# Stage ends without semaphore clears, later key transposes, up weights over freed rows, and three output products inside the recurrence's last item

**Profile.** One profiled execution on the slowest core, in us unless ns is written; L12 is line 12 of the kernel. 1 busy time (PEld: TensorE's weight loads), 2 busy tenths in 40 slices (PEclk: granted clock), 3 DMA queues, 4 the chain that ended last, 5 costly groups with the idle time before them and its releaser, 6 DMA issues.

```text
span 3285.5 us, 53359 instructions; the slowest of 8 cores (3237.4 to 3285.5 us)
## 1 busy us (share of the span) xinstructions
PE 2844.8 (87%) x17976; PEld 1470.7 (45%) x17976; DVE 1532.7 (47%) x2625; ACT 1300.6 (40%) x2913; POOL 329.4 (10%) x345
## 2 busy tenths in 40 slices
PE   2666777888999999989997999597779999999999
PEld 1444333334555555545553555243334444444444
DVE  2467787997433333324443444234513343434345
ACT  2456777943545454534443444214511111111110
POOL 2211111000000000012222222100010000000000
PEclk9898999999999999999998999799989999999999
DMA  9333221545663636344119110773074444444433
GB/s 183 116 97 97 78 78 45 104 103 135 143 150 101 145 102 149 93 85 93 55 56 155 57 55 30 187 151 65 1 103 82 73 78 77 75 80 71 84 67 113
DMA packets 176212, 312.93 MB, mean 95 GB/s; under 512 B 21456, under 2 KB 120912, under 8 KB 169040
## 3 DMA queue, kind: packets, MB, share of 16 engines
q0 software_dynamic: 115648, 118.14, 24.8%
q1 hardware_dynamic: 60304, 191.39, 18.0%
HBM read 398.27 MB, written 29.36 MB: 130 GB/s over the span
## 4 chain that ended last, share of the span: by engine, by line
PE 66%; ACT 11%; DVE 10%; issue 6%; DMA 3%; POOLq 2%; another core or an unknown queue 1%; ACTq 0%; DVEq 0%; SPq 0%; POOL 0%
PE ps L213 44%; PE ps L828 11%; PE fr_lg L520 3%; DVE A L1366 2%; ACT R L626 2%; PE fr_sm L532 2%; POOLq L95 2%; DVE Wh L268 2%; PE ps L878 2%; PE ps L865 2%; DMA Wh<-w_in 1%; DVE X L635 1%; DMA Wu<-w_up 1%; ACT X L573 1%
## 5 line engine op out<-in xcount | busy, mean ns | idle before, releaser
L213 PE MATMUL ps<-Wh,Wh 128*128 128x512 bf16 x3584 | 780.7, 380 | 22.3 <-SPq L102 19.6
L1960 DVE TENSOR_TENSOR hres<-ps,hres 128x512 f32<-128x512 f32 x512 | 353.4, 691 | 540.7 <-PE ps L213 475.3
L213 PEld LDWEIGHTS ps<-Wh,Wh 128*128 128x128 bf16 x3584 | 351.1, 98 | 446.7 <-issue 27.8
L828 PE MATMUL ps<-Wh,X 128*128 128x512 bf16 x2048 | 480.7, 381 | 6.8 <-DVE V L987 3.8
L1808 ACT ACTIVATE hx<-ps 128x512 f32<-128x512 f32 x128 | 76.4, 597 | 712.6 <-PE ps L213 712.6
L626 ACT ACTIVATE R<-fr_lg,absw 128x1024 bf16<-128x1024 f32 (+1 forms) x320 | 308.1, 1031 | 54.4 <-PE fr_lg L520 52.0
L213 PE MATMUL ps<-Wh,X 128*128 128x512 bf16 x1280 | 293.4, 383 | 30.4 <-DMA Wh<-w_in 20.5
L213 PE MATMUL ps<-X,Wh 128*128 128x128 bf16 (+1 forms) x2048 | 291.0, 299 | 18.4 <-ACT kk L1230 18.4
L828 PEld LDWEIGHTS ps<-Wh,X 128*128 128x128 bf16 x2048 | 191.5, 98 | 198.8 <-issue 11.1
L976 DVE TENSOR_TENSOR ptm<-ptb,maskT 128x512 bf16<-128x512 bf16 x288 | 122.1, 425 | 328.9 <-ACT ptb L922 317.8
L213 PE MATMUL ps<-Wh,Wu 128*128 128x512 bf16 x1024 | 226.5, 384 | 17.4 <-DMA Wu<-w_up 17.4
(11 more groups left out here) (228 smaller groups left out, 3129.7 us busy)
## 6 DMA issues: line engine op xcount, KB each, us to landing
X<-xnTs SPq DMA_DIRECT2D x48, 2048.0 KB, 10.5
QT<-xs SPq DMA_DIRECT2D x32, 1024.0 KB, 6.8
Wh<-w_down POOLq DMA_DIRECT2D x64, 512.0 KB, 8.9
Wh<-w_in POOLq DMA_DIRECT2D x10, 2048.0 KB, 32.8
xnTs<-xr SPq DMA_DIRECT2D x32, 512.0 KB, 7.1
Wh<-w_up POOLq DMA_DIRECT2D x8, 2048.0 KB, 22.0
Wu<-w_up POOLq DMA_DIRECT2D x7, 2048.0 KB, 22.6
xr<-xnTs SPq DMA_DIRECT2D x16, 512.0 KB, 6.9
```

The source lines that it names most:

```text
L213: i = pe.matmul(ps, lhs(c), rhs(c), start=(c == 0), stop=(c == n - 1))
L828: m = pe.matmul(KV[G % 2][:, :], x[:, G % 4, c, :], w[:, c, :], start=(c == 0), stop=(c == KC - 1))
L1960: dve.tensor_tensor(out=hres[:, qt, n * 512:(n + 1) * 512], in0=ps[3 + d % 3][:, :], in1=hres[:, qt, n * 512:(n + 1) * 512], op=ALU.add).t ...
```

**Timings so far.**

- median of 3 runs: 3289.82 us (3283.2 to 3555.52)
- the profiled execution's own time: 3287.07 us
- its span, slowest core (core 2): 3285.5 us
- spans of the 8 cores: 3237.4 to 3285.5 us
- TensorE busy: 2844.8 us, 87%
- VectorE, ScalarE, GpSimd busy: 1532.7, 1300.6, 329.4 us
- mean granted TensorE clock, core 2: 0.964

**Task.**

```python
def reference(x, mem, ...):
    h = x                                                      # (2, 4096, 2048)
    xn = rms_norm(h, norm_mix)
    proj = xn @ w_in                                           # 8272 columns
    y_h = hgrn2_group(hq, hf, hi, hg, lb, hgrn_onorm)          # S = diag(f) S + k v^T, o = S^T q
    y_a = dsa_group(aq, ak, av, iq, ik, iw, qnorm, knorm)      # indexer, top 256 keys, softmax
    h = h + concatenate([y_h, y_a]) @ w_out
    h = h + memory_cross_attention(rms_norm(h, norm_cross), rms_norm(mem, mem_norm), ...)
    h = h + square(relu(rms_norm(h, norm_mlp) @ w_up)) @ w_down   # 2048 -> 8192 -> 2048
    return h
```

**Modification.** Four parts. The stage end no longer clears anything: all engines wait for the five drains, and SyncE clears the old stage's semaphores later, inside the next stage. In the pairs the key transposes, and with them scores and output transposes, move one slot (half a tile) later. The first three products of the output projection run at the head of the recurrence's last item, from attention outputs that are loaded into another weight buffer; the tail then starts with the fourth, the banks are allocated for both stages, and the output weights of blocks 0 and 1 are issued two items later, those of block 3 ahead of those of block 2. The second block of up weights gets a buffer for the whole tail, in which the gain row and the normalised rows of the cross-attention live first, and it is issued, as one load, once the last of these rows is transposed.

```diff
     def barrier(dmas):
 ...
         for e in (pe, act, dve, pool, sp):
             e.drain().then_inc(stage_end, 1)
-        sp.wait_ge(stage_end, 5 * ends[0])
-        for s in held:
-            sp.sem_clear(s)
-            nc.release_semaphore(s)
-        held.clear()
-        sp.drain().then_inc(cleared, 1)
-        for e in (pe, act, dve, pool):
-            e.wait_ge(cleared, ends[0])
+        for e in (pe, act, dve, pool, sp):
+            e.wait_ge(stage_end, 5 * ends[0])
+        for s in cleared:
+            nc.release_semaphore(s)
+        cleared.clear()
+        retired.extend(held)
+        held.clear()
+
+    def clear_retired():
+        for s in retired:
+            sp.sem_clear(s)
+        cleared.extend(retired)
+        retired.clear()
 ...
-                at.setdefault(8 * P + 9 + q * 8 // cnt, []).append(n)
+                at.setdefault(8 * P + 10 + q * 8 // cnt, []).append(n)
-        kT_slot = {8 * B + 8: B for B in range(8 * NP)}
-        yT_slot = {8 * P + 22: P for P in range(8 * NP)}
-        yT_slot[SLOTS - 1] = yT_slot.pop(8 * (8 * NP - 1) + 22)
+        kT_slot = {8 * B + 9: B for B in range(8 * NP)}
+        yT_slot = {8 * P + 23: P for P in range(8 * NP - 1)}
+        yT_slot[SLOTS - 1] = 8 * NP - 1
 ...
# recurrence, SyncE
-            sp.wait_ge(q_pe, NI)
-            sp.dma_start(out=Wh[2][:, :, :], in_=yTs[:, :, 0:512]).then_inc(y_first, 16)
+            sp.wait_ge(v_pe, 4 * NI)
+            sp.dma_start(out=Wh[5][:, :, :], in_=yTs[:, :, 0:512]).then_inc(y_first, 16)
# recurrence, TensorE
+                if n == NI:
+                    pe.wait_ge(y_first, 16)
+                    pe.wait_ge(v_dve, 2 * NI)
+                    pe.wait_ge(v_act, 2 * NI)
+                    pe.wait_ge(sig, 4 * NI)
+                    pe.wait_ge(silu_g, NI)
+                    for k, bank in enumerate((VP, FP, GP)):
+                        if k < 2:
+                            pe.wait_ge(o_w[k], 16)
+                        proj(bank[:, :], lambda c: Wh[5][:, c, (k // 2) * 128:(k // 2 + 1) * 128], lambda c: Wh[k % 2][:, c, :]).then_inc(out_pe, 1)
                 if n:
                     pe_kT(n - 1)
# recurrence, GpSimd
-                if n == 7:
+                if n == 9:
                     wload(Wh[0][:, :, :], w_out, 0, 512, o_w[0])
                     wload(Wh[1][:, :, :], w_out, 512, 512, o_w[1])
-            pool.wait_ge(v_pe, 4 * NI)
-            wload(Wh[5][:, :, :], w_out, 1024, 512, o_w[2])
             pool.wait_ge(f_pe, 4 * NI)
             wload(Wh[4][:, :, :], w_out, 1536, 512, o_w[3])
+            pool.wait_ge(q_pe, NI)
+            wload(Wh[2][:, :, :], w_out, 1024, 512, o_w[2])
 ...
# tail
+        Wu1 = sb("Wu1", [128, KC, 512], BF16, es)
+        gx_b = Wu1[:, 0:8, :].rearrange("p c n -> p (c n)").bitcast(F32)
+        xnx = [Wu1[:, 8 + 4 * i:12 + 4 * i, :].rearrange("p c n -> p (c n)") for i in range(2)]
 ...
-            pool.wait_ge(T_pe, 2 * len(rows))
-            pool.wait_ge(wo_dve, 32)
-            wload(Wu[1][:, :, 0:256], w_up, 512, 256, wu_in[1])
-            wload(Wu[1][:, :, 256:512], w_up, 768, 256, wu1_half)
+            pool.wait_ge(T_pe, 2 * POS["x", 7] + 2)
+            pool.wait_ge(nst["x"], 8)
+            wload(Wu[1][:, :, :], w_up, 512, 512, wu_in[1])
 ...
         def run_pe_out():
             for k, (qt, n) in enumerate(OUT):
+                if k < 3:
+                    continue
```

More of the change, by code:

```diff
@@ L86, in build @@
     stage_end = nc.alloc_semaphore("stage_end")
-    cleared = nc.alloc_semaphore("stage_sems_cleared")
     ends = [0]
+    retired, cleared = [], []
     def barrier(dmas):
@@ L93, in barrier @@
             sp.wait_ge(s, v)
+        ends[0] += 1
         for e in (pe, act, dve, pool, sp):
             e.drain().then_inc(stage_end, 1)
-        ends[0] += 1
-        sp.wait_ge(stage_end, 5 * ends[0])
-        for s in held:
-            sp.sem_clear(s)
-            nc.release_semaphore(s)
-        held.clear()
-        sp.drain().then_inc(cleared, 1)
-        for e in (pe, act, dve, pool):
-            e.wait_ge(cleared, ends[0])
+        for e in (pe, act, dve, pool, sp):
[7 more added lines that the diff above has]
+        for s in retired:
+            sp.sem_clear(s)
+        cleared.extend(retired)
+        retired.clear()
     ones_sem = nc.alloc_semaphore("consts_ready")
@@ L808, in run_sp @@
                     sp.dma_start(out=xT[B % 2][:, :, :, :].rearrange("p j c t -> p j (c t)"), in_=xnTs[4 * (B % 8):4 * (B % 8) + 4].rearrange("j p f -> p j f")).then_inc(xn_in[B % 2], 16)
+                if B == 2:
+                    clear_retired()
                 if B >= 3:
@@ L1028, in build @@
     y_first = wsem("t_y_first")
+    PS, _ = banks(es_w2, 8, 0)
+    out_pe = wsem("t_out_pe")
     def stage_hgrn():
         es = contextlib.ExitStack()
-        (VP, FP, QP, GP, UP, OP), pt = banks(es, 6, 2)
+        (VP, FP, QP, GP, UP, OP), pt = PS[0:6], [PS[i][:, :].bitcast(BF16) for i in (6, 7)]
         SCP = QP
@@ L1094, in run_sp @@
                     sp.dma_start(out=xnT[n % 2][:, :, :, :].rearrange("p j c t -> p j (c t)"), in_=xnTs[4 * (n % 8):4 * (n % 8) + 4].rearrange("j p f -> p j f")).then_inc(xn_in[n % 2], 16)
+                if n == 3:
+                    clear_retired()
                 if n >= 4 and n % 2 == 0:
@@ L1448, in stage_tail @@
         es, es_c = contextlib.ExitStack(), contextlib.ExitStack()
-        ps, _ = banks(es, 8, 0)
-        PJ, S2, O2 = ps[0], (ps[1], ps[2]), (ps[3], ps[4])
+        ps = PS
+        PJ, S2, O2 = ps[4], (ps[1], ps[2]), (ps[3], ps[0])
+        OB = (ps[0], ps[1], ps[3], ps[2])
         pt = [ps[5][:, :].bitcast(BF16), ps[6][:, :].bitcast(BF16)]
@@ L1453, in stage_tail @@
         TXq, TXo = TX[:, 0:512], TX[:, 512:1024]
-        WOUT = [Wh[0], Wh[1], Wh[5], Wh[4]]
-        yT = [Wh[2], Wh[3]]
-        Wk, Wv, Wq = Wh[0], Wh[1], Wh[2]
+        WOUT = [Wh[0], Wh[1], Wh[2], Wh[4]]
+        yT = [Wh[5], Wh[3]]
+        Wk, Wv, Wq = Wh[0], Wh[1], Wh[5]
         Wo4 = Wh[3][:, :, :].rearrange("p (c a) n -> p c (a n)", c=4)
@@ L1461, in stage_tail @@
         memT = hx[:, :, :, :].rearrange("p a c t -> p (a c t)").rearrange("p (c t) -> p c t", c=KC)
-        gx_b = sb("gx_b", [128, D], F32, es_c)
+        Wu1 = sb("Wu1", [128, KC, 512], BF16, es)
+        gx_b = Wu1[:, 0:8, :].rearrange("p c n -> p (c n)").bitcast(F32)
         gxq_b, gxk_b = sb("gxq_b", [128, 128], F32, es_c), sb("gxk_b", [128, 128], F32, es_c)
-        xnx = [sb(f"xnx{i}", [128, D], BF16, es_c) for i in range(2)]
+        xnx = [Wu1[:, 8 + 4 * i:12 + 4 * i, :].rearrange("p c n -> p (c n)") for i in range(2)]
         xnm = ylast[:, :, :, :].rearrange("p a h t -> p (a h t)")
@@ L1480, in stage_tail @@
         y_in = [y_first, sem("t_y_second")]
-        wu1_half = wsem("m_wu1_second_half")
         x_in = [sem(f"t_x_in{i}") for i in range(8)]
         mem_in, g_in, gc_in, gm_in = sem("t_mem_in"), sem("t_gains_in"), sem("t_cross_gain_in"), sem("t_mlp_gain_in")
-        o_pe, o_dve = sem("t_out_pe"), sem("t_out_add")
+        o_pe, o_dve = out_pe, sem("t_out_add")
         nsq = {k: sem(f"t_rowsq_{k}") for k in "kxm"}
@@ L1507, in xn_of @@
         def xn_of(kind, t):
-            return xnm if kind == "m" else xnx[t % 2][:, :]
+            return xnm if kind == "m" else xnx[t % 2]
         def row_free(kind, t):
@@ L1533, in run_sp @@
                     sp.dma_start(out=mst[:, :], in_=memb[0:128, :]).then_inc(mem_in, 16)
-                    brow(gx_b[:, :], mem_norm[0:1, :], g_in)
+                    brow(gx_b, mem_norm[0:1, :], g_in)
                     brow(gxq_b[:, :], xqn[0:1, :], g_in)
@@ L1539, in run_sp @@
             sp.wait_ge(nst["k"], 2)
-            brow(gx_b[:, :], norm_cross[0:1, :], gc_in)
+            brow(gx_b, norm_cross[0:1, :], gc_in)
             sp.wait_ge(o_pe, 32)
@@ L1673, in pe_up @@
                 pe.wait_ge(wu_in[g % 2], 16 * (g // 2 + 1))
-            elif u == 10:
-                pe.wait_ge(wu1_half, 16)
             if u == 0:
@@ L1706, in run_pe_out @@
                     pe.wait_ge(o_dve, k - 3)
-                proj(ps[1 + k % 4][:, :], lambda c: yT[qt // 4][:, c, (qt % 4) * 128:(qt % 4 + 1) * 128],
+                proj(OB[k % 4][:, :], lambda c: yT[qt // 4][:, c, (qt % 4) * 128:(qt % 4 + 1) * 128],
                      lambda c: WOUT[n][:, c, :]).then_inc(o_pe, 1)
@@ L1905, in run_dve_out @@
                 dve.wait_ge(o_pe, k + 1)
-                dve.tensor_tensor(out=hres[:, qt, n * 512:(n + 1) * 512], in0=ps[1 + k % 4][:, :], in1=hres[:, qt, n * 512:(n + 1) * 512],
+                dve.tensor_tensor(out=hres[:, qt, n * 512:(n + 1) * 512], in0=OB[k % 4][:, :], in1=hres[:, qt, n * 512:(n + 1) * 512],
                                   op=ALU.add).then_inc(o_dve, 1)
@@ L1910, in run_dve_out @@
                     dve.wait_ge(mem_in, 16)
-                    dve_norm("k", 0, mst[:, :], gx_b[:, :])
+                    dve_norm("k", 0, mst[:, :], gx_b)
                 elif k == 12:
```

(10 more changed lines are left out.)

**Outcome.** Faster: a run takes 2.8% less time than it did.

The kernel after takes 3194.78 us (median of 4, 3193.68 to 3199.26) against 3288.52 us before: ratio 0.9722, 95% interval 0.9708 to 0.9735, 2.8% faster. The profiled execution took 3193.68 us; its cores span 3171.2 to 3192.1 us (before 3237.4 to 3285.5), on average 3182.8 (before 3263.8).

A forecast was written before the change was run, and what follows sets the result against it. The prediction took TensorE to bound the kernel almost everywhere, with gains where it stands still: 34 + 10 + 8 + 5 + 21 = 78 us off 3290, so 3212 us, range 3185 to 3242.

The forecast's parts named there:

- Key transposes: Attention pairs: 32 waits for normalised keys, 40.0 us, covered by eight more products half a tile later, except the last; 34 us.
- Gate weights in mid recurrence: Mid recurrence: gate product's 20.3 us wait shrinks as two output-weight loads come later; 10 us, anything from nothing to 18.
- Stage ends: Four stage ends: GpSimd's queue still holds the recurrence's end, but clears costing about 2.4 us there go; 8 us in all.
- Three products in the last item: Recurrence end: 10.4 us of products moved into waiting time, last item about 12 us later, late residual rows limit gain; 5 us.
- Up weights: First up products: 17.4 us wait for the second block goes by loading during cross-attention, slow products too; 21 us.
- The other side: Last item outlasts GpSimd's queue, gate load stays slow, next weight loads queue up: 3240 us; within 2% 0.34, slower 0.03.

**Why the prediction was right, and where its terms were off.**

The forecast was 3212 us (3185 to 3242), faster by 2.4%; measured 3194.78, faster by 2.8%. The direction and the places were right; the sum was 78 us where 93.7 came. Its terms missed both ways: the key transposes and the gate weights gave some 18 us more than forecast, the up weights alone some 8 us less (with an interval that reaches the forecast). That the sum is no further off is in part luck.

**The main cause.** The gain is idle time of TensorE before work that only had to be issued in another place: its busy time fell by 5.6 us alone. The largest part is the shift of the key transposes by half a tile: alone on the kernel before it takes 48 us off (34 to 62), and put back in the kernel after it costs 46 us (ratio 0.9863 against 0.9722). The others: output-weight loads two items later, 16 us alone and 15 us when put back; up weights early, 13 us (4 to 22) alone; stage ends without clears, some 9 us by the marks of the traces on the slowest core (2.5 up to the pairs, 1.1 at their end, 2.3 at the recurrence's, 3.0 at the kernel's), not tried alone; three products in the last item, 2 us by the traces and 9 us, from nothing to 18, by the ratio. That is 85 to 95 us, where 93.7 came by the medians and 91.4 by the ratio, within what the intervals leave.

**Key transposes, forecast 34 us: the term that was off most.** The prediction put one product half (1.9 us) in front of each transpose to cover a wait of 1.3 us, and expected the last wait, which has no products in front, to stay. The cover was right: of the 32 waits, 40.0 us in all, one of 0.3 us is left, and that is the last one, which had been 3.0 us. And a wait costs more than is listed: one that is listed with 1.25 us makes 1.41 us between starts, since a matmul is shown busy for 0.16 us after the next has started, which over 31 blocks is 5 us (an estimate). New waits take about as much back: on core 0, 4.8 us for token blocks (1.0 to 8.9 us by core) and 2.7 us instead of 0.2 for masked probabilities. The loads of token blocks took 21 and 24 us where they stand in the slowest core's chain, and a block now takes 18.7 us on average in the second pair of heads instead of 20.2; that this is why they come late is a reading, not tried. In all the stretch from the first to the last transpose is 40.2 us shorter on core 0. The Trainium skill, TensorE: Matmul & The Clock Gate, section "Wait — 56ns, not 53.3ns?", gives 215.7 ns from start to start for 512 columns at full clock; the trace agrees, 1.73 us for eight, while the rows show 1.89 us busy. The remaining 6 of the 46 us lie mostly behind the pairs: with the transposes back the cores take 1814.5 us on average from the first recurrence product to the end, against 1811.1, and the slowest core 1817.5 against 1810.7. What caused that stays open; the first product with the gate weights, in mid recurrence, waited at most 3.8 us there.

**Gate weights in mid recurrence, forecast 10 us, "anything from nothing to 18": mis-sized.** TensorE's first product with the gate weights had waited for their load, and the prediction took it that two output-weight loads fewer behind that load leave half of the wait. They leave none: 0 to 0.8 us on every core after, and the slowest core's recurrence is 21.7 us shorter. In time this part is worth 15 or 16 us. What the forecast did not look at is how the cores differ: before, they waited 6.9 to 24.1 us, and the three slowest cores were among those that waited 17.6 us and more. What varies between cores adds more to a metric of the slowest than its average. With the two loads put back, the recurrence and tail are 15.1 us longer on the slowest core and 8.4 us on average.

**Why those loads made the gate weights late** is half answered. That the two loads issued 11 us later do it is shown, by both edits, alone and in reverse. But they are issued behind the gate load, on the same queue. With the loads put back, the gate weights landed 47.9 to 53.7 us after their issue on the cores that had entered the recurrence 14 us later in their span than their neighbour (0 and 1, 2 and 3, ...), which waited 12.5 to 18.2 us, and after 38.3 to 39.6 us on the early ones, which waited 3.0 to 4.5 us; without them it was 31.0 to 36.3 us on early and late cores alike. If two neighbours start together, the early one's output-weight loads run just when the late one fetches its gate weights, and that speaks for bandwidth shared by two neighbours. But the traces count each core's time from its own start and do not place two cores against each other, and no run isolated it. The Trainium skill, HBM Reference, section "Specifications (TRN2)", gives one memory stack's bandwidth as shared by two cores (716 GB/s); no run here measures it. The Trainium skill, DMA: Bandwidth & Descriptors, section "Two DMAs through the same engine are not ordered", says that within one queue of one DMA engine descriptors start in order but are pipelined. The landings can't tell whether it is a core's own two loads or its neighbour's that take the time.

**Stage ends, forecast 8 us for clears: right, as far as the marks tell.** On the slowest core GpSimd's DMA queue still holds both stage ends, and TensorE follows 0.34 and 0.14 us behind it instead of 1.5 and 2.5 us. Not all clears moved into the next stage, though: the kernel after clears the front's semaphores in the pairs and the pairs' in the recurrence, and those of the recurrence and the tail not at all. So 2.3 and 3.0 of the 9 us stand where clears were left out, not moved.

**Three products in the last item, forecast 5 us: measured 2 to 3 us in the traces.** They delay the last item by 12.3 us, as forecast (about 12). That it still ends before GpSimd's queue held on the four longest cores only, where TensorE waits another 3.4 to 4.4 us for the queue. On the other four the item ends 0.7 to 1.9 us after the last weights have landed, and it holds the stage end itself; there the products had used up 11.2 to 11.7 us of waiting, as the kernel without them shows on its early cores. In the tail 2.7 of their 10.4 us are left (40.1 against 42.8 us to the memory transposes), because the products then wait 1.23 and 3.52 us for additions to residual rows, as forecast, and the first one runs slowly (16 matmuls in 5.50 us, against 3.46 at full clock).

**Up weights, forecast 21 us.** The slowest core gained 21.5 us there, but alone the part was worth 13 us (4 to 22): before, the wait was 17.4 us on the slowest core, but from none to 19.4 us over the eight, 7.5 on average.

**The other side.** The way to "not faster by 2%" that the prediction named began with the last item outlasting GpSimd's queue. On four of the eight cores that came about. It cost nothing in the metric, since these were the cores with the shorter spans, by 11.8 to 16.2 us against their neighbours; the rest of it, a gate load as slow as before, did not come.

**What to carry to other kernels.**

A wait of an engine in a pipelined stream costs more than the idle time shown: compare starts in two blocks, with and without it. Where a short wait recurs in every block, putting one more independent piece of work in front of it can be worth more than its waits add up to. With a metric of the slowest core, look at each wait core by core, in the forecast too; a bulk load that isn't needed soon belongs where no core is waiting for a needed one, and work moved ahead of a stage end pays only as far as its next input is there, and only as long as something else holds that stage end on every core.

**What the runs showed of the hardware.**

- Of each two neighbouring cores with the same work one was slower than the other in the profiled executions: by 26.9 to 41.5 us before, by 11.8 to 16.2 us after, by 18.5 to 28.5 us with the two loads put back. The mean granted clock does not tell which: after, core 1 took 3188.5 us at 0.970 and core 0 3175.3 us at 0.967, while core 7 took 3192.1 us at 0.966 and core 6 3180.3 us at 0.968.
- A matmul of 512 columns at full clock starts 0.216 us after the one before (eight in 1.73 us) and eight in a row are shown busy for 1.89 us, 0.16 us longer.
- GpSimd's drain lasts until its loads have landed: before, the last weight loads were issued by 2073.9 us and the last landed at 2103.15, and the drain ended at 2103.48; after, landing at 2039.37 and end at 2039.70; at the end of the pairs 1418.84 and 1419.17, 1380.77 and 1381.11. That is 0.33 to 0.34 us after the last landing each time.
- The same two 2,048 KB loads (query and gate weights) landed after a median 43.5 us before, with two more such loads issued 11 us behind them, and 27.7 us after, without (slowest core of each); the second of them after 42.0 to 59.6 and 31.0 to 36.3 us over the cores.
